# The delta rule's forming and row steps stand beside the input projection, and the layer's input is kept in device memory

**Trace summary.** One profiled execution on the slowest core, in us unless ns is written; L12 is line 12 of the kernel. 1 busy time (PEld: TensorE's weight loads), 2 busy tenths in 40 slices (PEclk: granted clock), 3 DMA queues, 4 the chain that ended last, 5 costly groups with the idle time before them and its releaser, 6 DMA issues.

```text
span 3963.2 us, 44512 instructions
## 1 busy us (share of the span) xinstructions
PE 3764.1 (95%) x18460; PEld 3114.7 (79%) x18460; DVE 2080.1 (52%) x3673; ACT 1388.4 (35%) x2106; POOL 86.1 (2%) x164
## 2 busy tenths in 40 slices
PE   8998989999999999999999978999999999799998
PEld 5985489999986678888887856888788877577886
DVE  5936757644456452333337476433633375765335
ACT  4434533212256442322226533222322256333222
POOL 0100001111000000000000000000000000000000
PEclk9998999999999999999999968999999999789999
DMA  6410014433320122232222201222222222012222
GB/s 222 153 47 1 1 43 131 126 125 128 104 69 27 43 85 98 97 111 99 98 96 80 85 6 43 91 96 99 85 100 96 96 83 82 22 33 85 97 100 80
DMA packets 92885, 333.33 MB, mean 84 GB/s; under 512 B 11365, under 2 KB 11533, under 8 KB 92429
## 3 DMA queue, kind: packets, MB, share of 16 engines
q1 hardware_dynamic: 77040, 278.10, 20.9%
q0 software_dynamic: 12800, 41.95, 3.5%
q10 hardware_dynamic: 2844, 10.44, 0.7%
HBM read 328.35 MB, written 2.10 MB: 83 GB/s over the span
## 4 chain that ended last, share of the span: by engine, by line
PE 88%; DVE 6%; ACT 5%; issue 1%; DMA 0%; DVEq 0%; ACTq 0%; SPq 0%
PE PS L511 74%; PE PS L1078 2%; PE PS L513 2%; PE PS L1094 1%; PE PS L1063 1%; PE PS L1066 1%; PE PS L1424 1%; PE PS L944 0%; PE PS L2394 0%; PE PS L716 0%; PE PS L1395 0%; PE PS L2023 0%; DVE H_r L680 0%; ACT ring_hi L371 0%; DVE XH L879 0%
## 5 line engine op out<-in xcount | busy, mean ns | idle before, releaser
L511 PE MATMUL PS<-arena_r,ring_hi 128*128 128x512 f32 (+1 forms) x6224 | 2104.8, 376 | 76.8 <-DVE H_r L680 69.7
L511 PE MATMUL PS<-arena_r,ring_r 128*128 128x512 f32 (+1 forms) x4752 | 1780.0, 375 | 0.0
L511 PEld LDWEIGHTS PS<-arena_r,ring_hi 128*128 128x128 f32 x6224 | 1167.2, 189 | 260.2 <-DVE H_r L680 60.8
L511 PE MATMUL PS<-H_r,ring_hi 128*128 128x512 f32 (+1 forms) x3280 | 1229.7, 375 | 0.0
L511 PEld LDWEIGHTS PS<-arena_r,ring_r 128*128 128x128 f32 x4752 | 896.5, 189 | 131.4
L380 DVE TENSOR_TENSOR ring_r<-ring,ring_hi 128x1024 fp32r<-128x1024 f32 x514 | 626.9, 1221 | 659.8 <-ACT ring_hi L371 659.3
L371 ACT ACTIVATE ring_hi<-ring 128x1024 fp32r<-128x1024 f32 x514 | 541.4, 1055 | 871.4 <-DMA ring<-weights_dram 863.6
L511 PEld LDWEIGHTS PS<-H_r,ring_hi 128*128 128x128 f32 x3280 | 621.9, 190 | 95.5 <-issue 3.1
L1654 ACT ACTIVATE arena<-PS 128x512 f32<-128x512 f32 x88 | 52.6, 598 | 528.6 <-PE PS L511 528.6
L1232 DVE SCALAR_TENSOR_TENSOR XH<-PS,mods,XH 128x256 f32<-128x256 f32 (+1 forms) x144 | 68.5, 524 | 235.3 <-PE PS L511 235.3
L342 DVE CAST arena_r<-arena 128x512 fp32r<-128x512 f32 (+1 forms) x184 | 74.1, 403 | 199.4 <-ACT arena L1278 196.4
(11 more groups left out here) (372 smaller groups left out, 3104.2 us busy)
## 6 DMA issues: line engine op xcount, KB each, us to landing
ring<-weights_dram SPq DMA_DIRECT2D x526, 512.0 KB, 3.3
rstd<-ada_later_dram POOLq DMA_DIRECT2D x54, 256.0 KB, 2.9
mean<-ada_later_dram POOLq DMA_DIRECT2D x53, 256.0 KB, 3.0
ada_extra<-ada_later_dram POOLq DMA_DIRECT2D x53, 256.0 KB, 3.0
XH<-xT_dram ACTq DMA_DIRECT2D x1, 3072.0 KB, 19.5
ring<-weights_dram ACTq DMA_DIRECT2D x4, 512.0 KB, 4.0
out_dram<-XH SPq DMA_DIRECT2D x8, 256.0 KB, 2.0
con<-second_dram ACTq DMA_DIRECT2D x1, 1536.0 KB
```

Of the source, the lines that this page charges most:

```text
L511: ins = pe.matmul(PS[:, o.bank, 0:hi - lo], w[:, 0, :], x, **flags)
```

**Timings so far.**

- runs, us: 3965.4, 3973.67, 3976.39
- profiled execution, span of its instructions, us: 3963.2
- TensorE busy: 3764.1 us, 95%
- VectorE busy: 2080.1 us, 52%
- ScalarE busy: 1388.4 us, 35%
- DMA: 333.33 MB, mean 84 GB/s

**Task.**

```python
x = layer_norm(ALPHA * x + swiglu_half(x, ffn1...))       # the layer's input to the mixing part
h = x @ w_in[l]                                           # the input projection, 3360 columns
(a_u, a_v, b_qkv, b_z, b_beta, b_decay, c_q, c_k, c_v, c_r, c_g) = split(h)
out_a = spatial_gating(gelu(a_u), gelu(a_v), ...)         # layer norm of v, a 128x128 mixing of tokens, times u
out_b = gated_deltanet(b_qkv, b_z, b_beta, b_decay, ...)  # short convolution, silu, l2 norm, the delta rule
out_c = gla(c_q, c_k, c_v, c_r, c_g, ...)                 # gated linear attention in chunks of 64
x = layer_norm(ALPHA * x + concatenate([out_a, out_b, out_c]) @ w_out[l])
```

```python
decay = exp(where(incl, gam[..., :, None] - gam[..., None, :], -inf))
lower = where(strict, beta[..., :, None] * (k @ k.T) * decay, 0)
u_base, w_state = solve(eye + lower, [beta * v, beta * exp(gam) * k])   # unit triangular
p_intra = (q @ k.T) * decay
u = u_base - w_state @ s;  o = (q * exp(gam)) @ s + p_intra @ u;  s = exp(gam_last) * s + k_dec.T @ u
```

**Change tried.**

- `in_plan` has its tiles in another order: gates, eight convolved (k and q), GLA's q and k, four gelu tiles, four convolved (v), z, GLA's values, r. `stream` follows. Tiles 4 to 22 take turns in three banks (5 to 7), not four.
- The forming stage is gone. Its steps hang on tiles 9 to 18: spreads behind tiles 9 to 12, key products behind 10 to 13, query products behind 16 and 17, with VectorE's and ScalarE's parts beside the tiles that follow. Gate logarithms, squares, sums, rows, roots and the turning of the rows move to tiles 4 to 8.
- The row steps of the inverse hang on tiles 15 to 25 on VectorE, and the two transposes on tile 25.
- `units_solve_*` takes the place of `units_*` and `solve_*`: the products of the solve and those of the units in one written order. The output products of GLA come last.
- The keys in the product with the state are weighted by beta * exp(gam) in one step (`weighted_keys_*`) at the start of that stage, in place of a second weighting of k * beta in the recurrence.
- The decay matrices now lie in the place of x. So x (2 MB) is stored to device memory beside tile 4, on ScalarE's queue, and loaded back at the start of the mix; VectorE waits for the store before its first argument and for the load before the first evacuation of the out projection.
- Areas, banks and semaphores move accordingly.

```diff
-                s += ftiles(w, (1408, 1536)) + ftiles(w, (512, 1024)) + ftiles(w, (1536, 2560)) + ftiles(w, (2576, 2832))
-                s += ftiles(w, (3088, 3344)) + ftiles(w, (0, 512)) + ttiles(w, (2832, 3088))
+                s += ftiles(w, (1408, 1536)) + ftiles(w, (512, 1024)) + ftiles(w, (2576, 2832)) + ftiles(w, (256, 512)) + ftiles(w, (0, 256))
+                s += ftiles(w, (1536, 2560)) + ttiles(w, (2832, 3088)) + ftiles(w, (3088, 3344))
...
             if part:
                 pe.wait_ge(l2_std.sem, 8 * l + 4)
+                pe.wait_ge(so_lt.sem, so_lt.at("pe", 7))
...
+        def keep_input_act(act, l, normed):
+            act.wait_ge(affine_done.sem, normed)
+            if l:
+                act.wait_ge(x_back.sem, 16 * l)
+            act.dma_start(x_d.rearrange("p (k t) -> p k t", k=KD), XL).then_inc(x_kept.sem, 16)
         def in_plan(l):
+            normed = Norms.affine
             banks.first = 4
             t = [ftile(x_x, LAT, "dve", rows_dve_to([(be, 0, 8), (de, 32, 8), (gl, 64, 16)], CTX))]
-            t += [ftile(x_x, LAT, "act", conv_first_tap(l, i), post=conv_dve(l, i), late=conv_act(i)) for i, m in enumerate(CONV_ORDER)]
+            def convolved(i):
+                return ftile(x_x, LAT, "act", conv_first_tap(l, i), post=conv_dve(l, i), late=conv_act(i))
+            t += [convolved(i) for i in range(3)]
+            banks.first = 5
+            t += [convolved(i) for i in range(3, 8)]
+            t += [ftile(x_x, LAT, "dve", copy_dve(to_lat(d))) for d in (qg, kg)]
+            t += [ftile(x_x, LAT, "act", func_act(to_lat(d), ACT.Gelu_apprx_tanh)) for d in (vp_[:, 0, :], vp_[:, 1, :], up_[:, 0, :], up_[:, 1, :])]
+            t += [convolved(i) for i in range(8, 12)]
             t += [ftile(x_x, LAT, "act", func_act(to_lat(zp[:, m, :]), ACT.Silu)) for m in range(4)]
-            t += [ftile(x_x, LAT, "dve", copy_dve(to_lat(d))) for d in (qg, kg)]
+            banks.first = 4
+            t.append(ttile(x_x, range(NCT, NT), 2, "act", copy_act(lambda lo, hi: vg[:, lo // P - NCT, :])))
             t += [ftile(x_x, LAT, "act", func_act(to_lat(rg[:, m, :]), ACT.Silu)) for m in range(2)]
-            t += [ftile(x_x, LAT, "act", func_act(to_lat(d), ACT.Gelu_apprx_tanh)) for d in (up_[:, 0, :], up_[:, 1, :], vp_[:, 0, :], vp_[:, 1, :])]
-            t.append(ttile(x_x, range(NCT, NT), 2, "act", copy_act(lambda lo, hi: vg[:, lo // P - NCT, :])))
             banks.first = 0
             gates = t[0]["outs"][0]
             t[4]["beside_pe"] = lambda pe: gla_gate_pe(pe, l, gates)
+            t[4]["beside_act"] = lambda act: (gate_logs_act(act, l, gates), keep_input_act(act, l, normed))
             t[5]["beside_act"] = lambda act: gla_gate_act(act, l)
+            t[5]["beside_dve"] = lambda dve: gate_sums_dve(dve, l)
+            t[6]["beside_act"] = lambda act: (l2_squares_act(act, l, 0), gate_rows_act(act))
             t[6]["beside_dve"] = lambda dve: gla_gate_dve(dve)
-            t[7]["beside_act"] = lambda act: l2_squares_act(act, l, 0)
-            t[8]["beside_pe"] = lambda pe: l2_sums_pe(pe, l, 0)
-            t[8]["beside_act"] = lambda act: gate_logs_act(act, l, gates)
-            t[9]["beside_act"] = lambda act: l2_roots_act(act)
-            t[9]["beside_dve"] = lambda dve: gate_sums_dve(dve, l)
-            t[10]["beside_dve"] = lambda dve: l2_scale_dve(dve, 0)
-            t[11]["beside_act"] = lambda act: l2_squares_act(act, l, 1)
-            t[12]["beside_pe"] = lambda pe: l2_sums_pe(pe, l, 1)
-            t[12]["beside_act"] = lambda act: gate_rows_act(act)
-            t[13]["beside_act"] = lambda act: l2_roots_act(act)
-            t[14]["beside_dve"] = lambda dve: (l2_scale_dve(dve, 1), zero_rows_dve(dve, l))
-            t[15]["beside_pe"] = lambda pe: turn_rows_pe(pe, l)
-            t[16]["beside_act"] = lambda act: (turned_rows_act(act), high_rows_act(act))
-            t[17]["beside_pe"] = lambda pe: turn_keys_pe(pe, l)
-            t[18]["beside_dve"] = lambda dve: (key_rows_dve(dve, l), low_rows_dve(dve))
+            t[6]["beside_pe"] = lambda pe: l2_sums_pe(pe, l, 0)
+            t[7]["beside_act"] = lambda act: l2_roots_act(act)
+            t[7]["beside_dve"] = lambda dve: zero_rows_dve(dve, l)
+            t[7]["beside_pe"] = lambda pe: turn_rows_pe(pe, l)
+            t[8]["beside_act"] = lambda act: (turned_rows_act(act), high_rows_act(act))
+            t[8]["beside_dve"] = lambda dve: l2_scale_dve(dve, 0)
+            t[9]["beside_dve"] = lambda dve: low_rows_dve(dve)
+            t[9]["beside_pe"] = lambda pe: form_spread_pe(pe, l, 0)
+            t[10]["beside_act"] = lambda act: (l2_squares_act(act, l, 1), form_exp_act(act, 0))
+            t[10]["beside_dve"] = lambda dve: form_args_dve(dve, l, 0)
+            t[10]["beside_pe"] = lambda pe: (form_keys_pe(pe, 0), form_spread_pe(pe, l, 1))
+            for p in (1, 2, 3):
+                t[10 + p]["beside_act"] = lambda act, p=p: (form_exp_act(act, p), compact(act, p - 1))
+                t[10 + p]["beside_dve"] = lambda dve, p=p: (form_keys_dve(dve, p - 1), form_args_dve(dve, l, p))
+                t[10 + p]["beside_pe"] = lambda pe, p=p: (form_keys_pe(pe, p), form_spread_pe(pe, l, p + 1) if p < 3 else None)
+            t[14]["beside_act"] = lambda act: compact(act, 3)
+            t[14]["beside_dve"] = lambda dve: (form_keys_dve(dve, 3), identity_dve(dve))
+            t[14]["beside_pe"] = lambda pe: l2_sums_pe(pe, l, 1)
+            t[15]["beside_act"] = lambda act: l2_roots_act(act)
+            t[15]["beside_dve"] = lambda dve: (blocks_dve(dve), rows_dve_of_inverse(dve, 0, 3))
+            t[16]["beside_dve"] = lambda dve: l2_scale_dve(dve, 1)
+            t[16]["beside_pe"] = lambda pe: (form_queries_pe(pe, l, 0), form_queries_pe(pe, l, 1))
+            t[17]["beside_dve"] = lambda dve: (form_queries_dve(dve, 0), form_queries_dve(dve, 1))
+            t[17]["beside_pe"] = lambda pe: (form_queries_pe(pe, l, 2), form_queries_pe(pe, l, 3))
+            t[18]["beside_dve"] = lambda dve: (form_queries_dve(dve, 2), form_queries_dve(dve, 3))
+            t[18]["beside_pe"] = lambda pe: (form_close_pe(pe), turn_keys_pe(pe, l))
+            t[19]["beside_dve"] = lambda dve: (key_rows_dve(dve, l), rows_dve_of_inverse(dve, 3, 6))
+            t[20]["beside_dve"] = lambda dve: rows_dve_of_inverse(dve, 6, 11)
             t[20]["beside_pe"] = lambda pe: turn_values_pe(pe, l)
-            t[21]["beside_dve"] = value_rows_dve
+            t[21]["beside_dve"] = lambda dve: (value_rows_dve(dve), rows_dve_of_inverse(dve, 11, 13))
+            t[22]["beside_dve"] = lambda dve: rows_dve_of_inverse(dve, 13, 18)
+            t[23]["beside_dve"] = lambda dve: rows_dve_of_inverse(dve, 18, 24)
+            t[24]["beside_act"] = lambda act: act.wait_ge(so_ld.sem, l + 1)
+            t[24]["beside_dve"] = lambda dve: rows_dve_of_inverse(dve, 24, 28)
+            t[25]["beside_dve"] = lambda dve: (rows_dve_of_inverse(dve, 28, 31), inverses_dve(dve))
             return together(t, 4)
 
         R4 = area(18944, 512)
-        R4T = area(19456, 4, P)
-        kbeta = area(19968, 4, 512)
+        R4T = area(19968, 4, P)
+        kbeta = area(8192, 4, 512)
...
+        def units_solve_pe(pe, l):
+            weighted_keys_pe(pe)
+            sgu_mean_pe(pe)
+            solve_y32_pe(pe)
+            sgu_squares_pe(pe)
+            solve_off32_pe(pe)
+            solve_y64_pe(pe, 0)
+            solve_y64_pe(pe, 1)
+            sgu_turn_pe(pe)
+            gla_turn_pe(pe)
+            solve_corner_pe(pe, 0)
+            solve_y64_pe(pe, 2)
+            sgu_mix_pe(pe)
+            solve_corner_pe(pe, 1)
+            solve_y64_pe(pe, 3)
+            solve_corner_pe(pe, 2)
+            solve_corner_pe(pe, 3)
+            so_topc.advance("pe", 4)
+            gla_updates_pe(pe)
+            gla_scores_pe(pe)
+            gla_outputs_pe(pe)
...
+        def units_solve_act(act, l):
+            solve_y32_act(act)
+            sgu_squares_act(act)
+            solve_off32_act(act)
+            sgu_root_act(act)
+            gla_exps_act(act)
+            solve_y64_act(act, 0)
+            solve_y64_act(act, 1)
+            sgu_turned_act(act)
+            gla_turned_act(act)
+            solve_y64_act(act, 2)
+            solve_y64_act(act, 3)
...
-            return pair(area(22016 + 512 * h, 512)) if h < 4 else pair(H[:, h - 2, CTX:TOK])
+            return pair(X[:, h, CTX:TOK])
...
+        def form_spread_pe(pe, l, p):
+            if p == 0:
+                pe.wait_ge(gr_lo.sem, l + 1)
+                pe.wait_ge(gr_tc.sem, l + 1)
+            else:
+                pe.wait_ge(so_kb.sem, so_kb.at("pe", p - 1))
+            spread(pe, PS[:, 0, :], "selp", P * p, mean_r).then_inc(so_beta.sem, 1)
+            for s in range(2):
+                if p >= 1:
+                    pe.wait_ge(so_arg.sem, so_arg.at("pe", 2 * p - 2 + s))
+                ins = spread(pe, PS[:, 1 + s, :], "sel", P * (2 * p + s), be_r)
```

(73 more changed lines are left out.)

309 lines of the change are left out of this document (133 added, 176 removed).

**Predicted.** TensorE carries nearly all of the chain. Per layer, projection +44.3, units and solve -30.8, recurrence -2.1, mix +0.4 give +11.8; two layers, +23.6 on a median of 3973.7, give 3997 us, range 3952 to 4018.

**After the run.** The kernel now needs 1.0% more time.

| | before | after |
|---|---|---|
| median of the runs, us | 3972.4 | 4011.6 |
| range of the four runs each, us | 3965.4 to 3976.4 | 4008.5 to 4013.3 |
| span of the profiled execution, us | 3963.2 | 4006.7 |
| TensorE busy | 3764.1 us, 95% | 3783.1 us, 94% |

The ratio is 1.0100, 95% interval 1.0085 to 1.0114. The forecast was 3997, slower, in a range from 3952 to 4018. The span of the profiled execution after is 1.8 us under that execution's time (4008.5), so time and span are not quite the same number. One execution of b0_before_busy (4300.8 us) and one of c1_relaxed (16582.4 us), two kernels further down, ran in a far slower state; the ratios leave them out, and without them the two medians would be 3966.3 and 3984.4.

The account below looks back on a forecast made before the run.

Parts of the forecast that it names:

- The front: Input projection, tiles 4 to 8: crowded ScalarE makes TensorE wait 18.5 us plus 3.4 for the clock, 21.9 us a layer.
- wait for the squares: Projection, behind tile 6: TensorE waits 7.8 us for ScalarE's first square; 6 to 10 us named as a sign.
- The spread's wait: Projection, behind tile 9: VectorE's low parts of the rows come out late, 1.8 us more.
- The middle: Projection, pair loops at tiles 11 to 13 and query products behind 16: waits with two slow clocks, 11.7 us a layer.
- VectorE's tail: End of the projection: last row steps and two transposes end some 2 us behind TensorE, +2.0 us.
- 190 to 200: Sign for the forecast: the projection takes 190 to 200 us; under 175 us would show it wrong.
- The stage behind: Units and solve behind the projection, forming gone: 64 us against 94.8, -30.8; recurrence -2.1 a layer.
- the 57 to 70: Sign against the prediction: it is wrong if the stage for units and solve is outside 57 to 70 us.
- A: Rival: TensorE stays fed, waits of 21.9 and 11.7 go, a layer comes to -21.8: 3930 us; chance 0.10.
- B: Rival: front waits, middle doesn't: 3974 us (chance 0.18); with output products at full clock too, 3961 us (0.10).
- C: Rival: solve stage keeps 70 us and slabs come late behind the store, +6 and +5 a layer: 4019 us; chance 0.10.
- The drain: Front, ScalarE's table switches: about 1.38 us added to each, 16 us more a layer, about 4030 us; chance 0.02.

Follow-up runs that it names:

- b0_before_busy: Kernel before, plus 11, 20 and 18 products without use ahead of three waits of TensorE in the units: 3966.5 us, ratio 0.9985.
- c1_relaxed: b2 with tile 4 in its old bank, GLA logarithms at tile 20, a pair's products one tile behind its arguments: 3984.5 us, ratio 1.0026.
- e4: Kernel after, plus eight and twelve products without use ahead of two waits of TensorE in units and solve: 3997.8 us, ratio 1.0066.
- e3: Kernel after with the GLA gate's ScalarE part moved from tile 5 to 9, its VectorE part from 6 to 10: 4011.6 us, ratio 1.0109.
- e2: Kernel after with plain copies for exponentials, logarithms and sigmoid of gate and norm steps, so no table loads there; output wrong: 3983.5 us, ratio 1.0039.
- e6: Kernel after with the 31 row steps and both transposes back at the start of units and solve: 4049.4 us, ratio 1.0200.
- e5: Kernel after without the store of x to device memory and its load back: 4007.4 us, ratio 1.0077.
- b2: b1 plus products without use at five waits of the units and solve stage: 3984.8 us, ratio 1.0036.
- b1: Kernel after with ScalarE's work in the front spread out by reordering tiles and steps, nothing left out: 3998.1 us, ratio 1.0075.
- c2: c1_relaxed with steps reordered at its remaining waits and more products without use: 3939.7 us, ratio 0.9922.

**Why the prediction was right, and where it wasn't.**

**The front (forecast 21.9 with clocks).** Right in mechanism and sum, wrong in one sentence: that three banks "only shorten the lead". They made a wait of their own of 4.2 us, which took most of the wait for the squares (7.8 forecast, 1.7 measured, outside the 6 to 10 that were named as its sign). With four banks the forecast waits come out at 7.1 and 8.5. Since ScalarE's line carries the end, the error cost nothing. The spread's wait was 2.1 (1.8). In layer 0 the waits are 18.0 us and the products behind them ran some 7.6 us at the lower clock, which costs 3.8: 21.8 (an estimate, from the clock's rows and the timeline).

**The middle.** Waits of 2.1 (forecast 3.1), 3.0 (2.1) and 3.1 (3.1); VectorE's tail 2.8 (2.0). All waits together are 29.0 us against 28.8 forecast. The projection itself is 206.9 and 209.6 us from its first to its last product (167.1 + 42.3 = 209.4 forecast); the "190 to 200" among the signs belongs to the window of the earlier trace rows, where it is 191.7.

**The stage behind.** Here the error is. The waits fit: 2.8, 3.6 and 5.4 us in both layers (forecast 2, 4.3, 5.3), and so does the recurrence (34.9 and 34.3 us; 36.4 - 2.1 = 34.3 forecast). Units and solve, forecast at 64 us, took 66.6 in layer 0 and 74.7 in layer 1. The latter lies outside the 57 to 70 that the prediction had named: by its own sign it is wrong for that stage in layer 1. The term that was mis-sized is the clock. I took the output products at the lower level and the rest much as before; in layer 1 the clock is low for 78.5 us on end, where the old order had 58.0.

Of the 43.5 us between the spans the prediction has 23.6. 5.1 of the rest arise ahead of the change, in unchanged code, and are no cost of it. The other 14.8 are 11.6 and 3.9 behind the two projections and 1.6 in mixes and feed-forwards, less 2.3 in the projections. So layer 1's stage is most of the distance between 3997 and 4011.6. e4 shows the link to the waits; e3 and e2, with the same stage and the same instructions, show that 10 us of it can come or go with nothing changed in it. That the moment at which the projection ends decides this is my reading; no run shows it. With another such moment the measured time could as well have come out some 10 us lower or higher, so how near the forecast is to it is in part luck.

**The row steps** are hidden, as forecast, to within 2 us (e6). **The transfers of x** cost nothing that the profile shows (e5). The issue took 0.60 us on ScalarE's queue (forecast 0.4), beside a table load.

**The rivals.** A (TensorE stays fed) failed at the point named for it: 20 us of ScalarE's work ahead of the first square. B's hidden middle did not come. C (4019) had units and solve keep 70 us, and their mean is 70.7, but for another reason: not the store and not poorer overlap, but the clock. 4011.6 lies between C's time and the forecast's, nearer to C's. The drain is refuted: the load at 2156.70 starts 0.02 us behind the end of the first tap before it and ends at 2157.98, and the silu behind it starts at 2158.00. So the Trainium skill (ScalarE: Activation LUTs, What ACT_TABLE_LOAD costs) has the load right, 1.28 us, and its drain of 1.38 us isn't in this trace.

**What to carry to other kernels.**

When work moves beside a stage that another engine fills, add up the helpers' work tile by tile in their written order: the bound is their running sum, not their share of the stage. Moving the point at which the main engine waits gains nothing while that sum stands; taking work out of it, or into a lighter stretch, does. And a wait on TensorE costs more than its length, since the stretch behind it can run at half clock. Products without use in a wait that can't be removed helped, by 3 to 11 us a layer in e4 and by 3.4 in b0, but how much clock comes back can't be told beforehand: b2's gave 16.3 us in one layer and took 2.3 in the other. And when the same stage differs by 10 us between two traces with nothing changed in it, a gain of a few us in the median says little about the edit; compare the stages.

**What I had not expected of the hardware.**

- The same stage, instruction for instruction (826 product records), took 101.9 us at a granted clock of 0.70 (b1, layer 1), 104.2 at 0.68, 111.7 at 0.62 and 114.1 at 0.60 (e3, layer 0).
- The lower clock lasts long after waits are over: 30.7 us in e4 with TensorE busy for 27.5 of them. What ends such a stretch stays open; in c2, with products in nearly every wait of the stage, none behind the projections was longer than 13.7 us.
- The Trainium skill (TensorE: Matmul & The Clock Gate, A second HAM failure mode: psum-queue depth-cycling) tells of a bf16 kernel in which TensorE pauses only briefly, but often, and whose clock swings between its two levels by it. Here too the clock was lost with TensorE busy 83% of the time, but it didn't swing: it stayed at the lower level for 78.5 us on end, with two longer waits (3.6 and 5.4 us) in it. Filling waits shortened that stretch (e4).
